# Turning the output tiles inside the next tile, and the last stores on SyncE

## What was changed

TensorE turns tile m - 1 after the first of the three units of tile m, across the seam of the rounds too, and turns the last tile alone at the end. For that the two rounds of the last layer are written out on TensorE. ScalarE takes one turned tile at the end of each tile but the first, and the last one after all. GpSimd stores seven tiles; SyncE stores the eighth and waits for it on a semaphore of its own.

```diff
--- before.py
+++ after.py
@@ -128,7 +128,7 @@
 PE_TAPS = [(DVE_TILES[-1], w, SHARED_TAPS - 1) for w in range(SHARED_TAPS)] + [(PE_TILE, w, TAPS - 1) for w in range(TAPS)]
 TILES_IN_ORDER = (1, 3, 0, 2, 6, 5, 4, 7)
 
-STORED = {"pool0": 2, "conv": 4, "attn": 4 + 2 * HEADS, "pool1": 6 + 2 * HEADS, "end": 6 + 2 * HEADS + 2 * KT}
+STORED = {"pool0": 2, "conv": 4, "attn": 4 + 2 * HEADS, "pool1": 6 + 2 * HEADS, "end": 4 + 2 * HEADS + 2 * KT}
 
 
 def constants():
@@ -334,7 +334,7 @@
         ident_in, vecs_in, lam_in, hist_in = sem("ident_in"), sem("vecs_in"), sem("lam_in"), sem("hist_in")
         rows_in = [sem(f"rows_in{s}") for s in range(2)]
         ready0 = sem("ready0")
-        stored, moved = sem("stored"), sem("moved")
+        stored, moved, last_stored = sem("stored"), sem("moved"), sem("last_stored")
         act_seq, dve_seq, pool_seq = sem("act_seq"), sem("dve_seq"), sem("pool_seq")
         pads_ready, pool_sums = sem("pads_ready"), sem("pool_sums")
         hn_ready, diff_ready, mix_hi_ok, mix_lo_ok = sem("hn_ready"), sem("diff_ready"), sem("mix_hi_ok"), sem("mix_lo_ok")
@@ -474,6 +474,13 @@
             sp.wait_ge(units_done, UNIT["pool1"])
             sp.dma_start(hist_rows[:], state_pool[1].rearrange("b j d -> (b j) d")).then_inc(hist_in, 16)
             load_ffn(3)
+            tb = TP["end"] + 2 * (KT - 1)
+            sp.wait_ge(tp_taken, tb + 1)
+            sp.dma_start(y_prompt[0].rearrange("(b p) c -> p b c", p=P)[:, :, D - P:D],
+                         y_sb[:, KT - 1, 0:SEQ].rearrange("p (b c) -> p b c", b=4)).then_inc(last_stored, 16)
+            sp.wait_ge(tp_taken, tb + 2)
+            sp.dma_start(y_sample[:, 0, D - P:D], y_sb[0:DEC, KT - 1, SEQ:SEQ + P]).then_inc(last_stored, 16)
+            sp.wait_ge(last_stored, 32)
             sp.wait_ge(moved, 48)
             sp.wait_ge(stored, 16 * STORED["end"])
 
@@ -574,31 +581,37 @@
                 with pe.Fori(1, FT // 2) as i:
                     for j in range(4):
                         unit(At(u + j, 4, i), At(m0 + j, 4, i), xin_hi, xin_lo)
-                with pe.Fori(0, 2) as i:
+
+                def down(i):
                     for c in range(4):
-                        m = At(m0 + 2 * FT + c, 4, i)
+                        m = at(m0 + 2 * FT + c, 4, i)
                         for j, (k0, k1) in enumerate(((0, 8), (8, 16), (16, FT))):
                             def before(k):
 
                                 pe.wait_ge(h_lo_ok, FT * layer + k + 1)
-                            unit(At(u + 2 * FT + 3 * c + j, 12, i), m, h_hi, h_lo, k0, k1, FT,
+                            unit(at(u + 2 * FT + 3 * c + j, 12, i), m, h_hi, h_lo, k0, k1, FT,
                                  before if c == 0 else None)
-                        if layer == 3:
-                            if c:
-                                y_tile(m0, i, c - 1)
-                            if c == 3:
-                                y_tile(m0, i, 3)
-
-            def y_tile(m0, i, c):
-
-                pe.wait_ge(evacuated, i * 4 + (m0 + 2 * FT + c + 1))
-                tb = TP["end"] + 2 * c
-                pe.wait_ge(tp_taken, i * 8 + (tb - 1))
+                            if layer == 3 and j == 0 and i + c:
+                                y_tile(m0, 4 * i + c - 1)
+
+                if layer < 3:
+                    with pe.Fori(0, 2) as i:
+                        down(i)
+                else:
+                    for i in range(2):
+                        down(i)
+                    y_tile(m0, KT - 1)
+
+            def y_tile(m0, m):
+
+                pe.wait_ge(evacuated, m0 + 2 * FT + m + 1)
+                tb = TP["end"] + 2 * m
+                pe.wait_ge(tp_taken, tb - 1)
                 for b in range(4):
-                    last = pe.transpose(bank6[:, b * P:(b + 1) * P], x_out[:, c, b * P:(b + 1) * P], ident)
+                    last = pe.transpose(bank6[:, b * P:(b + 1) * P], x_out[:, m % 4, b * P:(b + 1) * P], ident)
                 last.then_inc(tp_full, 1)
-                pe.wait_ge(tp_taken, i * 8 + tb)
-                pe.transpose(bank7[0:DEC, 0:P], x_out[:, c, SEQ:T], ident).then_inc(tp_full, 1)
+                pe.wait_ge(tp_taken, tb)
+                pe.transpose(bank7[0:DEC, 0:P], x_out[:, m % 4, SEQ:T], ident).then_inc(tp_full, 1)
 
             def conv_mixer():
                 u, m0 = UNIT["conv_in"], TILE["conv_in"]
@@ -994,19 +1007,21 @@
                                 split(n + j)
                         if layer < 3:
                             updated(r + 1, m0 + 2 * FT, m, c, gain)
-                        else:
-
-                            for t in (c - 1, c)[c == 0:1 + (c == 3)]:
-                                col = m.start - c + t
-                                tb = TP["end"] + 2 * col
-                                take_batch(tb, y_sb[:, col, 0:SEQ], bank6[:, :])
-                                take_batch(tb + 1, y_sb[0:DEC, col, SEQ:SEQ + P], bank7[0:DEC, 0:P])
+                        elif i + c:
+                            take_y(m.start - 1)
+
+                def take_y(m):
+                    tb = TP["end"] + 2 * m
+                    take_batch(tb, y_sb[:, m, 0:SEQ], bank6[:, :])
+                    take_batch(tb + 1, y_sb[0:DEC, m, SEQ:SEQ + P], bank7[0:DEC, 0:P])
+
                 if layer < 3:
                     with act.Fori(0, 2) as i:
                         down(i)
                 else:
                     for i in range(2):
                         down(i)
+                    take_y(KT - 1)
 
             def conv_mixer():
                 u, m0 = UNIT["conv_in"], TILE["conv_in"]
@@ -1865,7 +1880,7 @@
                     pool_e.dma_start(v_rows_s[0, b, 0], vs_rows_sb[rows_b, :]).then_inc(stored, 16)
                 add_squares(5)
                 add_squares(6)
-            for m in range(KT):
+            for m in range(KT - 1):
                 tb = TP["end"] + 2 * m
                 pool_e.wait_ge(tp_taken, tb + 1)
                 pool_e.dma_start(y_prompt[0].rearrange("(b p) c -> p b c", p=P)[:, :, m * P:(m + 1) * P],
```

## The program it belongs to

```python
def swiglu(h, w_gate, w_up, w_down):
    return (jax.nn.silu(h @ w_gate) * (h @ w_up)) @ w_down
...
for i in range(DEPTH):                       # DEPTH = 4
    ...
    xp = xp + swiglu(rmsnorm(xp, norm_ffn[i]), ffn_w_gate[i], ffn_w_up[i], ffn_w_down[i])
    xs = xs + swiglu(rmsnorm(xs, norm_ffn[i]), ffn_w_gate[i], ffn_w_up[i], ffn_w_down[i])
return (xp, xs, ...)                         # xp (1, 512, 1024), xs (8, 1, 1024), float32
```

## Baseline

| | us |
|---|---|
| median of 3 runs | 2254.21 (2250.06 to 2254.46) |
| profiled execution, its own time | 2252.45 |
| its span | 2250.2 |
| TensorE matmuls busy (PE) | 2102.0 (93%) |
| VectorE busy (DVE) | 1079.6 (48%) |
| ScalarE busy (ACT) | 952.1 (42%) |
| GpSimd busy (POOL) | 326.5 (15%) |
| mean granted TensorE clock | 0.975 |

### Profiler output for the unedited kernel

The page is one execution under the profiler, slowest core; times in us unless marked ns, Lnnn a source line. Parts: engine busy times, 40 slices in busy tenths (PEclk is TensorE's granted clock), DMA queues, the critical chain, the costliest instruction groups (busy, mean ns, idle before and its releaser), DMA issues. The chain is left out here.

```text
span 2250.2 us, 41629 instructions
## 1 busy us (share of the span) xinstructions
PE 2102.0 (93%) x17072; PEld 2029.2 (90%) x17072; DVE 1079.6 (48%) x1446; ACT 952.1 (42%) x1280; POOL 326.5 (15%) x294
## 2 busy tenths in 40 slices
PE   2899999999889999999899979999999949999998
PEld 1899999999369999999899959999999939999998
DVE  5644443359955444433366655444432284444321
ACT  3543432255764434322477753443432234343221
POOL 4200000048921000000111114000000140000000
PEclk9999999999899999999999989999999969999999
DMA  4233332342003333322433252333332313333231
GB/s 135 68 92 93 93 90 86 96 103 75 29 22 89 90 93 93 91 86 77 150 113 102 69 205 76 88 93 93 90 89 87 88 30 91 87 92 93 87 106 52
DMA packets 345054, 201.53 MB, mean 90 GB/s; under 512 B 7465, under 2 KB 337481, under 8 KB 344932
## 3 DMA queue, kind: packets, MB, share of 16 engines
q1 hardware_dynamic: 341460, 193.21, 29.1%
q0 software_dynamic: 3504, 7.06, 1.1%
HBM read 193.51 MB, written 8.60 MB: 90 GB/s over the span
## 5 line engine op out<-in xcount | busy, mean ns | idle before, releaser
L487 PE MATMUL acc<-xin_hi,w_hi 128*128 128x260 f32 x3456 | 984.1, 285 | 11.0 <-issue 6.9
L487 PE MATMUL acc<-xin_hi,w_lo 128*128 128x260 f32 x3456 | 978.5, 283 | 0.0
L487 PE MATMUL acc<-xin_lo,w_hi 128*128 128x260 f32 x3456 | 975.5, 282 | 0.0
L925 ACT ACTIVATE w_hi<-raw 128x1024 fp32r<-128x1024 f32 (+1 forms) x332 | 344.9, 1039 | 992.1 <-PE acc L487 974.9
L487 PEld LDWEIGHTS acc<-xin_hi,w_hi 128*128 128x128 f32 x3456 | 652.4, 189 | 22.9 <-issue 17.9
L487 PEld LDWEIGHTS acc<-xin_lo,w_hi 128*128 128x128 f32 x3456 | 652.0, 189 | 0.3
L487 PEld LDWEIGHTS acc<-xin_hi,w_lo 128*128 128x128 f32 x3456 | 652.2, 189 | 0.0
L1264 DVE TENSOR_TENSOR w_lo<-raw,w_hi 128x1024 fp32r<-128x1024 f32 (+1 forms) x332 | 406.3, 1224 | 351.5 <-ACT w_hi L925 351.5
L487 PE MATMUL acc<-h_hi,w_hi 128*128 128x260 f32 x1408 | 397.9, 283 | 0.0
L487 PE MATMUL acc<-h_lo,w_hi 128*128 128x260 f32 x1408 | 397.9, 283 | 0.0
L487 PE MATMUL acc<-h_hi,w_lo 128*128 128x260 f32 x1408 | 397.5, 282 | 0.0
(11 more groups left out here) (281 smaller groups left out, 1977.4 us busy)
## 6 DMA issues: line engine op xcount, KB each, us to landing
raw<-in_ffn_w_gate SPq DMA_DIRECT2D x88, 512.0 KB, 3.9
raw<-in_ffn_w_up SPq DMA_DIRECT2D x88, 512.0 KB, 3.9
raw<-in_ffn_w_down SPq DMA_DIRECT2D x64, 512.0 KB, 4.1
raw<-in_ffn_w_down SPq DMA_DIRECT2D x32, 384.0 KB, 3.5
raw<-in_attn_w_qkv SPq DMA_DIRECT2D x24, 512.0 KB, 3.9
raw<-in_conv_w_in SPq DMA_DIRECT2D x16, 512.0 KB, 4.0
raw<-in_conv_w_out SPq DMA_DIRECT2D x8, 512.0 KB, 4.1
in_mix<-in_cache_k SPq DMA_DIRECT2D x8, 512.0 KB, 5.1
```

The costliest lines, as they stand in the source:

```text
L487: last = pe.matmul(acc[:, b, 0:HALF], w[:, w_tile * P:(w_tile + 1) * P], v[:, h * HALF:(h + 1) * HALF], start=start and t == 0, stop=stop ...
L925: act.activation(w_hi[n.slot(2)][:, 0:cols], raw[:, n.slot(4), 0:cols], ACT.Copy).then_inc(split_hi, 1)
```

## A guess before measuring

TensorE was taken to bound the kernel; 1.4 us at the seam plus 0.9 us from earlier issue of the last stores gave 2.3 us, about 0.1%. Forecast 2251.8 us, 8 in 10 between 2248.5 and 2254.8.

## On the chip

Change in run time: -0.28%.

The kernel after takes 2246.1 us in the median of 14 runs (2242.14 to 2249.08), the kernel before, in the runs beside it, 2251.86 us (2249.41 to 2254.46). The ratio is 0.9972 with a 95% interval of 0.9964 to 0.9980: faster by 0.28%, or 6.3 us, where 2.3 us were forecast and 2248.5 was the lower end of the range. The ratio is taken over all these runs; the two medians lie 5.8 us apart. The profiled executions say the same: a span of 2244.0 us (2245.97 us for the execution) against 2250.2 us.

A forecast was written before the change was run, and what follows sets the result against it.

The forecast's parts named there:

- the seam: Between the two rounds of the last down projection: TensorE's 2.49 us wait, less 2 x 0.55, leaves 1.4 us gained.
- an earlier issue of the last stores: At the end: free SyncE issues the last pair 0.7 to 1.1 us sooner than GpSimd, entered as 0.9 us.
- let the last transposes start 0.35 us sooner: At the end: last transposes need only the eviction ending at 2240.00 + 0.70; about 0.35 us, part of the issue gain.
- 1.4 + 0.7 and 1.4 + 1.1: Seam gain of 1.4 us plus SyncE's earlier issue of the last two stores, 0.7 to 1.1 us.
- took the landing for alike: Last stores: SyncE's transfers assumed to land like GpSimd's last ones, which took 2.8 us and 2.2 us in the median.
- The fear of written-out rounds: Last projection on TensorE: written-out rounds should cost little, at worst 1.7 us of idle share over 131 us.
- The strongest way to the slower side: Longer program fetched less smoothly, or late SyncE store: some 5 us of stalls, 2257 us; slower by over 0.2%: 0.05.
- SyncE's strided store land as late as its loads: Last store, alternative in the slower case: landing after 3.8 to 4.2 us; some 5 us of such stalls gives 2257 us.
- 13% for faster by over 0.2%: Whole kernel: chance 0.13 for faster by over 0.2%, against 0.82 for within 0.2% and 0.05 for slower.

## Review

### Why the time fell by more than was forecast

**The direction was right, and the part up to the landing of the last store came near.** Before, TensorE stopped between the fourth and the fifth tile, at the seam of the two rounds, to turn two tiles (transpose them back to rows of tokens) one behind the other. The forecast gave 1.4 us for that and about 0.9 us for an earlier issue of the last stores, 2.3 us together. In the traces SyncE is past its last wait for a transfer at 2243.6 instead of 2245.7, 2.1 us sooner.

**The terms inside it missed both ways, so that their sum came near is in part luck.** The seam gave 1.6 us: besides the 1.4 us of idle time, the first two tiles after TensorE's pause had taken 31.89 us and not 2 x 15.83. The forecast then let the last transposes start 0.35 us sooner. It overlooked that the seventh tile's turn, 0.55 us, had run under the eviction of the eighth tile (VectorE's step that takes its sum out of PSUM), and inside the eighth tile it runs on TensorE's path. After, the eviction starts 0.96 us sooner and the last transposes 1.29 us sooner (2239.80 against 2241.09), not 1.4 + 0.35. The stores are issued 1.6 and 1.9 us sooner, where 1.4 + 0.7 and 1.4 + 1.1 were forecast, and the last one lands about 0.2 us quicker: SyncE is past it 2.0 us after its issue, against 2.2 us before.

**The step that failed: the end was taken to follow the landing of the last store.** The forecast added up seam and issue, took the landing for alike, and put what follows the landing at nothing. Before, that was not so: 4.5 us passed between SyncE's last wait and the end. GpSimd's drain at the end of the kernel took 6.9 us and came with its last store: it began at 2243.1, was under way while that store was issued (2243.45 to 2243.96), and ended at 2250.0, 4.3 us after SyncE had seen everything land. With the change GpSimd's last store is tile seven's, turned and stored while the eighth tile is computed, so the drain starts at 2230.5 and is over before the last matmul. That GpSimd's drain no longer holds up the end is the main cause of the measured gain: the time between SyncE's last wait and the end fell from 4.5 to 0.4 us, 4.1 of the 6.3 us. The row that tells of it was in the trace of before, at the line where the engines leave the block; the forecast read only busy instructions, among which a drain does not count, and the 6.2 us between the last issue and the end of the span were not asked about.

Four kernels bear this out. With the change in place but the last pair of stores given back to GpSimd, the time was that of before (ratio 0.9998, 0.9989 to 1.0007). With the old kernel and only the last pair of stores issued by SyncE, the ratio was 0.9995 (0.9986 to 1.0004), because GpSimd still stored the seventh tile late and its drain began 1.8 us after the last eviction had started. With the old kernel and the last two pairs on SyncE, it was 0.9980 (0.9972 to 0.9989), 4.5 us, with no change on TensorE. With the new kernel and a memset of 0.20 us on GpSimd at the end, it was 0.9991 (0.9983 to 1.0000), so most of the gain of the change (0.9972) was lost to an instruction that stores nothing.

**So the two parts of the change need each other.** The last pair of stores on SyncE helps little while GpSimd is kept late by the tile before; the turn inside the next tile helps little while GpSimd still has a late store of its own. The sum by the two traces: 1.0 us up to the last eviction (by its terms 1.1, 1.6 at the seam less the 0.55 us of the turn that moved onto the path), 1.1 us from there to SyncE's last wait (5.7 against 4.6), 4.1 us behind it; 6.2 us in all, as between the spans, against 6.3 us by the ratio.

**The fear of written-out rounds did not come true.** The strongest way to the slower side was that a longer program is fetched less smoothly. Every tile's 132 matmuls took 15.83 or 15.84 us, written out, and 15.83 us in the loop away from the seam. Nor did SyncE's strided store land as late as its loads (3.8 to 4.2 us): issued at 2241.11, it was in by 2243.6, after 2.5 us at most.

**Range and chances.** The range ended at 2248.5 because it held only the 2.3 us and the spread of the runs, and 13% for faster by over 0.2% was too little: the same blind spot. The starting point adds to the miss in microseconds: the forecast counted from 2254.21, the median of three runs, while 14 runs beside the kernel after gave 2251.86. So of the 5.7 us between 2251.8 and 2246.1 some 2.4 are the starting point, and the ratio (0.9989 forecast, 0.9972 measured) is the fairer comparison. How the seam would do by itself no run timed; its 1.6 us rest on the rows of the two traces.

### What to carry to other kernels

Ask of the trace what every engine does between the last transfer's landing and the end of the span, the drains at the kernel's end among them. If GpSimd's last instruction ends less than some 6 us before all the rest is done (its drain was over 5.8 to 6.1 us behind that instruction here), give its last work, whether store or memset, to another queue, and all of it that is late: in the old kernel, moving one pair of stores gave no gain clear of the uncertainty (ratio 0.9995, 0.9986 to 1.0004), moving two gave 4.5 us. And a piece of work moved into a busy stretch is free only if it did not already run under something else, as the 0.55 us of the seventh tile's turn did.

### What the hardware showed that was not expected

- GpSimd's drain at the end of the kernel took 6.1 to 6.9 us in the six kernels traced. Behind a store it starts before that store's record does and runs beside it (2243.1 against 2243.45 to 2243.96 in the kernel before). Counted from the end of GpSimd's last instruction to the end of the drain it is 5.8 to 6.1 us in all six, behind five stores and one memset. ScalarE's drain took 0.7 us, VectorE's 0.7 us, TensorE's 0.4 to 0.8 us, SyncE's 7 ns. Why GpSimd's is so long stays open.
- It does not stand for GpSimd's own transfers in flight: with its last store 10 us old, it still took 6.1 us.
- A store of 4 KB issued by SyncE at 2241.56 let SyncE pass at 2243.6, after 2.0 us; GpSimd's last ones before took 2.2 us in the median. The Trainium skill, in "DMA: Bandwidth & Descriptors", section "Anatomy of one DMA — SWDGE (gpsimd) path", puts the fixed part of a transfer issued by GpSimd at about 2.0 us, most of it the receipt of the write. The trace agrees with the sum, 2.2 us for 4 KB; its division no run here shows.
- The stretch ahead of the last eviction differs by up to 5.9 us between profiled executions (the eviction starts at 2235.12 in one kernel and at 2241.04 in another), and by 4.9 us between two whose program is the same up to there (2235.12 and 2240.00), more than most effects here. Counting from one event near the end gave 10.2, 9.9, 8.8, 8.6, 5.2 and 5.0 us, which the timed ratios follow in their order.
